# A gated FFN's activation and product, moved from SBUF to a PSUM bank

### What is the reference?

```python
def _conv_ffn(h, rows, cols, w_up, dw_w, dw_b, w_down):
    bsz, t, _ = h.shape
    z = h @ w_up                                   # 1024 -> 2 * 2816
    z = _dwconv2d(z.reshape(bsz, rows, cols, -1), dw_w, dw_b).reshape(bsz, t, -1)
    u, g = jnp.split(z, 2, axis=-1)
    return (u * jax.nn.gelu(g)) @ w_down           # 2816 -> 1024
```

### Which lines change?

Gelu writes its result into the first 256 columns of the PSUM bank from which the gate half's taps were read. The product is written over it, and both parts of the split read it there. TensorE may write the next up projection of the gate half into this bank once the low part is done, where it waited for the taps alone; the value half's bank is waited for as before. ScalarE's middle taps may overwrite their SBUF buffers once gelu has read the gate half's and the product the value half's.

```diff
+        def product_of(p):
+            return ps[:, 2 * (p % 2) + 1, 0:OWN]
...
                     if p >= 2:
-                        pe.wait_ge(ffn_tap, tapped(p - 2, s))
+                        pe.wait_ge(*((act_lo, p - 1) if s else (ffn_tap, tapped(p - 2, 0))))
                     columns(ps[:, 2 * (p % 2) + s, 0:WIN], (W_UP, s * NP + p), h2, 0, WIN).then_inc(up_mm, 1)
...
             def middle_tap(p, s):
                 a.wait_ge(up_mm, 2 * p + 2 - s)
                 if p >= 2:
-                    a.wait_ge(*((act_done, p - 1) if s else (act_lo, p - 1)))
+                    a.wait_ge(*((gelu_done, p - 1) if s else (act_done, p - 1)))
...
-                a.activation(yf[p % 2][1], yf[p % 2][1], ACT.Gelu_apprx_tanh).then_inc(gelu_done, 1)
+                a.activation(product_of(p), yf[p % 2][1], ACT.Gelu_apprx_tanh).then_inc(gelu_done, 1)
...
-                a.activation(a16[p % N_ACT][:, 0], yf[p % 2][0], ACT.Copy).then_inc(act_hi, 1)
+                a.activation(a16[p % N_ACT][:, 0], product_of(p), ACT.Copy).then_inc(act_hi, 1)
...
-                v.tensor_tensor(yf[p % 2][0], yf[p % 2][0], yf[p % 2][1], ALU.mult).then_inc(act_done, 1)
+                v.tensor_tensor(product_of(p), product_of(p), yf[p % 2][0], ALU.mult).then_inc(act_done, 1)
...
-                v.tensor_tensor(a16[p % N_ACT][:, 1], yf[p % 2][0], a16[p % N_ACT][:, 0].bitcast(F32), ALU.subtract)\
+                v.tensor_tensor(a16[p % N_ACT][:, 1], product_of(p), a16[p % N_ACT][:, 0].bitcast(F32), ALU.subtract)\
                  .then_inc(act_lo, 1)
```

### Where does the old version spend its time?

One profiled execution on the slowest core, in us unless ns is written; L12 is line 12 of the kernel. 1 busy time (PEld: TensorE's weight loads), 2 busy tenths in 40 slices (PEclk: granted clock), 3 DMA queues, 4 the chain that ended last, 5 costly groups with the idle time before them and its releaser, 6 DMA issues.

```text
span 648.8 us, 8485 instructions; the slowest of 8 cores (636.8 to 648.8 us)
## 1 busy us (share of the span) xinstructions
PE 580.9 (90%) x3110; PEld 500.2 (77%) x3110; DVE 530.3 (82%) x911; ACT 309.1 (48%) x516; POOL 315.7 (49%) x195
## 2 busy tenths in 40 slices
PE   5679999999979988889969999999999999999870
PEld 3268879969978977864856698898998988989850
DVE  1551999998977999967888768888888888888887
ACT  2133664179779876965023533433443344334330
POOL 0025788736650451140132485557556665575452
PEclk7579999899989998979979999999999999999985
DMA  8989995011332141166651452434434334344401
GB/s 238 335 264 312 280 304 168 1 66 67 131 132 95 69 127 38 66 176 203 237 177 54 141 194 99 160 117 139 136 130 137 123 131 161 118 138 135 162 2 65
DMA packets 23482, 94.53 MB, mean 146 GB/s; under 512 B 2704, under 2 KB 2832, under 8 KB 21136
## 3 DMA queue, kind: packets, MB, share of 16 engines
q1 hardware_dynamic: 22432, 90.31, 42.5%
q10 hardware_dynamic: 1008, 3.67, 1.7%
HBM read 92.92 MB, written 1.05 MB: 145 GB/s over the span
## 4 chain that ended last, share of the span: by engine, by line
DVE 44%; PE 30%; ACT 10%; DMA 6%; issue 5%; POOL 3%; SPq 1%; DVEq 0%; ACTq 0%; POOLq 0%
DVE work L1476 24%; PE ps L533 15%; DVE work L1458 7%; DMA work<-w_ada 6%; PE ps L711 5%; PE ps L673 4%; PE ps L658 3%; DVE work L1149 2%; ACT work L854 2%; POOL ring L1518 2%; ACT work L1007 2%; DVE work L1192 2%; DVE work L1182 2%; ACT work L847 2%; DVE work L1178 1%
## 5 line engine op out<-in xcount | busy, mean ns | idle before, releaser
L1518 POOL TENSOR_TENSOR ring<-work,ring 128x1024 fp32r<-128x1024 f32 x82 | 201.6, 2470 | 198.8 <-ACT ring L784 158.8
L533 PE MATMUL ps<-x,ring 128*128 128x384 f32 (+1 forms) x1344 | 249.9, 343 | 6.0 <-POOL ring L1518 4.7
L533 PEld LDWEIGHTS ps<-x,ring 128*128 128x128 f32 x1344 | 238.8, 190 | 18.5 <-POOL ring L1518 10.6
L1476 DVE SCALAR_TENSOR_TENSOR work<-ps,work 128x252 f32<-128x252 f32 (+1 forms) x352 | 167.3, 480 | 36.6 <-ACT work L1007 26.4
L533 PE MATMUL ps<-x,keep 128*128 128x260 f32 (+2 forms) x864 | 116.3, 295 | 7.6 <-DVE work L1149 6.8
L533 PEld LDWEIGHTS ps<-x,keep 128*128 128x128 f32 x864 | 113.4, 194 | 9.7 <-issue 8.8
L784 ACT ACTIVATE ring<-work 128x1024 fp32r<-128x1024 f32 x82 | 84.1, 1049 | 30.3 <-DMA work<-w_mix 19.4
L1539 POOL TENSOR_SCALAR work<-work,mod 128x260 f32<-128x260 f32 x64 | 54.5, 867 | 54.9 <-DMA work<-x_slot 54.9
L754 PE MATMUL ps<-ring,x 128*128 128x512 f32 x264 | 67.1, 404 | 8.1 <-POOL ring L1518 7.6
L754 PEld LDWEIGHTS ps<-ring,x 128*128 128x128 f32 x264 | 49.0, 192 | 24.2 <-issue 13.8
L1136 DVE SCALAR_TENSOR_TENSOR work<-ps,pars,work 128x384 f32<-128x384 f32 x100 | 55.2, 609 | 0.8
(11 more groups left out here) (148 smaller groups left out, 562.5 us busy)
## 6 DMA issues: line engine op xcount, KB each, us to landing
work<-w_up SPq DMA_DIRECT2D x44, 512.0 KB, 3.7
work<-w_ada SPq DMA_DIRECT2D x32, 512.0 KB, 10.5
work<-w_mix SPq DMA_DIRECT2D x24, 512.0 KB, 8.1
work<-w_down SPq DMA_DIRECT2D x22, 512.0 KB, 4.2
work<-x_slot SPq DMA_DIRECT2D x8, 1040.0 KB, 6.7
work<-w_ada SPq DMA_DIRECT2D x8, 1024.0 KB, 19.3
work<-gate ACTq DMA_DIRECT2D x7, 512.0 KB, 3.8
work<-rows SPq DMA_DIRECT2D x2, 1024.0 KB, 5.3
```

Source lines behind the costliest of these rows:

```text
L533: mm = pe.matmul(dst, w[:, a, k * P:(k + 1) * P], x[:, b, k, lo:lo + n], start=k == 0 and i == 0, stop=k == KT - 1 and i == 2)
L1476: v.scalar_tensor_tensor(out=part, in0=z_of(p, s)[:, dr:dr + OWN // GRID_W, at:at + w], scalar=tap_w[:, p, s, k:k + 1], in1=part, op0=ALU. ...
L1518: g.tensor_tensor(hi[:, 1], land[LAND_OF[i]], hi[:, 0].bitcast(F32), ALU.subtract)\
```

### How fast was the old version?

| what | value |
|---|---|
| time, median of 3 runs | 650.4 us |
| lowest and highest of them | 648.62 and 682.07 us |
| span of the profiled execution, core 7 (slowest) | 648.8 us |
| spans of the eight cores | 636.8 to 648.8 us |
| busy over the span: TensorE matmuls | 580.9 us (90%) |
| busy over the span: VectorE | 530.3 us (82%) |
| busy over the span: ScalarE | 309.1 us (48%) |
| busy over the span: GpSimd | 315.7 us (49%) |
| 560 to 600 us (FFN): TensorE, VectorE, GpSimd busy of 40 us | 39.37, 34.39, 24.60 us |
| the same stretch: granted TensorE clock | 1.00 |
| product L1458, x22, mean | 2129 ns |
| gelu L1013 and high part L1019, x22 each, mean | 418 ns, 418 ns |

### What was predicted before the run?

TensorE was to bound the FFN after the start's wait: 388.0 + 20 x 8.6 + 22 x 2.84 = 622.5 us (624.9 with 8.72) against 631.2 before, 6 to 9 us gained; forecast 643 us, range 637 to 650.

### Faster or slower?

New time over old: 0.9773, so faster.

| what | before | after |
|---|---|---|
| time, median | 649.5 us | 634.0 us |
| ratio after / before, 95% interval | | 0.9773 (0.9751 to 0.9795) |
| span of the profiled execution (core 7 in both) | 648.8 us | 632.0 us |
| first up projection starts | 366.02 us | 363.50 us |
| last down projection ends | 631.24 us | 614.54 us |

The kernel became 2.3% faster, some 14.7 us (13.3 to 16.2 by the interval); the ratio leaves out one disturbed run of before, of 682 us. In the profiles 14.2 us of it lie between the first up and the last down projection. The 2.5 us by which the first up projection starts earlier lie ahead of everything that was changed, and what follows the last down projection takes 17.6 and 17.5 us.

A forecast was written before the change was run, and what follows sets the result against it.

The forecast's parts named there:

- VectorE sets the pace, and its work falls to 9.8 us a pair: Steady FFN loop: VectorE sets 11.8 us a pair; one product source in PSUM cuts its work by 2.0 us.
- TensorE becomes the limit, so that only part of the 2.0 us counts: Steady FFN loop: TensorE is right behind at about 11.45 us, so some 0.35 us is gained on about 18 pairs.
- TensorE's own pace: FFN loop: up projections 8.6 us a pair (8.72 with a small weight stall), down projection 2.84 us, about 11.45 together.
- the new wait at the start: FFN start: pair 2's up projection can't begin before the low part of pair 0 ends, at 388.0 us.
- the more cautious of two sums: End of the last down projection: 624.9 us with 8.72 us of up projections a pair, against 622.5 with 8.6.
- The other side named: Product in PSUM still takes 2.4 us beside GpSimd, pair stays 11.8: about 653 us; over 2% slower got 0.04.

### Why the kernel became faster, and why the prediction of 643 us was too high

**The main cause.** The FFN goes through 22 pairs, each of 128 value and 128 gate channels, and multiplies the two halves of each. Before, this product read both its sources from SBUF on VectorE while GpSimd was splitting weight tiles, and it ended only 0.28 us after GpSimd's instruction: 2.43 us (median) instead of 0.43. With gelu's result in PSUM it has one SBUF source and takes 0.43 us in all 22 pairs. This took 2.0 us a pair from VectorE, which had set the pace at 11.8 us, and left the pace to TensorE at 11.11 us. Three runs show it. With gelu alone in PSUM and the product written to SBUF, the kernel took 629.9 us; with the product written to PSUM but both sources in SBUF, 648.4 us, as before. With everything left in SBUF but GpSimd's split cut to 64 of 1024 columns, the product took 0.43 us and the kernel 628.1 us, so that it takes both, two SBUF sources and GpSimd's instruction beside them. The Trainium skill, page "SBUF — State Buffer", section "Who interferes with whom", states such a rule: "A DVE instruction with two SBUF inputs contends with a GpSimd instruction that reads SBUF". Its section "SBUF: two separate sides" adds that the one that starts first has the shared ports for the whole instruction, and the other is held. The traces agree: before, the product that starts at 487.36 us ends at 489.81, behind a GpSimd instruction that had started first and runs to 489.52:

```profile
487.10 2.42 POOL L1518 TENSOR_TENSOR ring<-work,ring 128x1024 fp32r<-128x1024 f32 x1
```

**Right: VectorE sets the pace, and its work falls to 9.8 us a pair.** TensorE waits for nothing in the loop after, and VectorE idles 2.3 us in one of its waits alone. While it still had a backlog at the start, two products lay 391.46 - 381.71 = 9.75 us apart:

```profile
381.71 0.43 DVE L1462 TENSOR_TENSOR ps<-ps,work 128x256 f32<-128x256 f32 x1
...
391.46 0.43 DVE L1462 TENSOR_TENSOR ps<-ps,work 128x256 f32<-128x256 f32 x1
```

**Right: TensorE becomes the limit, so that only part of the 2.0 us counts.** With one tap of the convolution left out in each half, which takes 1.0 us a pair from VectorE, the kernel took 629.1 us, and even a pair whose product was still held up (2.65 us) took 11.10 us.

**The step that failed, and most of the miss: TensorE's own pace.** The prediction took 8.6 us for a pair's up projections and 2.84 us for a down projection, 11.44 us a pair. Measured after: 8.35 and 2.76 us, 11.11 a pair. Over the 20 up and 22 down projections that it counted, that is 20 x 0.25 + 22 x 0.08 = 6.8 us. Its terms were read from a loop in which TensorE was held up. In the loop before, the up projections of a pair took 499.10 - 490.14 = 8.96 us from their start to that of the down projection, though only 0.24 us of wait is listed between them:

```profile
499.10 1.16 PE L754 MATMUL ps<-ring,x 128*128 128x512 f32 x4 [0.24 <-POOL ring L1518]
```

```profile
PEld ps L533 <- POOL ring L1518: 3.9, 14, 0.5
PE ps L754 <- POOL ring L1518: 3.0, 13, 0.2
```

(Waits of TensorE's weight loads and matmuls in the kernel before, 440 to 600 us: total, times, longest.) The weight loads stood up to 0.5 us for GpSimd's tiles in the middle of the up projections, while the matmuls show as busy: their busy time had waits in it. The kernel before had a row at TensorE's own pace, ahead of the loop, where the weights lay ready:

```profile
366.02 16.94 PE L533 MATMUL ps<-x,ring 128*128 128x384 f32 x96 [1.11 <-DVE x L1434]
```

96 matmuls in 16.94 us are 8.47 us a pair, modelled end included, and nearer to 8.35 than the 8.6 that was used. The late weights were VectorE's doing as well: in the loop before, ScalarE took its part of a weight tile's split at 490.62 us, behind the high part at 489.85, which had waited 4.24 us for VectorE's product, and GpSimd's part followed at 491.74. That they vanish with VectorE's delay is shown by the run with one tap fewer in each half, where the split on GpSimd was left as it was and TensorE waited 0.2 us for it in the whole FFN (0.6 us at most on any core). How the 0.6 us a pair divides over single waits wasn't measured.

**Right in kind, mis-sized: the new wait at the start.** That the up projection of pair 2 (the third pair) must wait for the low part of pair 0 (VectorE's part of splitting the product, the last to read the PSUM bank that gelu's result now takes) was foreseen, 22.0 us after the first up projection. On core 7 it came after 21.0 us, since pair 0's product was no longer stretched either (1.77 us before, 0.43 after; it began 0.3 us later); on the other seven cores it came after 19.5 to 20.2 us. But the prediction left out the clock: on core 7, after 4.11 us of waiting, the matmuls ran at a granted clock of 0.50 at first, and 2.4 us were lost there. The wait and the clock together are 6.5 of the 6.6 us that the changed kernel's FFN takes there over 22 pairs of 11.11 us (251.0 against 244.4). The other cores waited 2.5 to 3.2 us, and six of them lost 1.5 to 1.6 us behind it, one next to nothing. With gelu alone in PSUM, which frees the bank with the product, seven cores waited 0.2 to 0.7 us and lost next to nothing behind it, and the kernel took 629.9 us, 4.1 us less than the changed one; a typical core's FFN stretch was 244.9 us against 249.0. The Trainium skill, page "TensorE: Matmul & The Clock Gate", section "What's actually happening", tells of two clocks, 1.2 and 2.4 GHz, the lower one after idling. The trace agrees: the granted clock is 0.50 right behind the wait on core 7 and 1.00 in the loop.

**The sum.** Predicted for the FFN stretch of core 7, with 8.6 us for a pair's up projections: 22.0 + 172.0 + 62.5 = 256.5 us. Measured: 251.0. The terms of the miss are -6.8 for TensorE's pace, -1.0 for the earlier end of pair 0's low part and +2.4 for the clock, -5.4 in all. The rest of the distance from 643 to 634 us is that 643 leaned to the more cautious of two sums (1.3 us of it), and some 2 us that the profiles show ahead of the FFN or that lie within the interval of the ratio.

**The other side named.** That the product would still take 2.4 us beside GpSimd happened in no product of the changed kernel.

### What carries over to other kernels?

A VectorE instruction whose time is a multiple of its like beside a running GpSimd instruction is worth a look at its sources: moving one of two from SBUF to PSUM is enough, and the result can stay where it was. When the engine that sets the pace is relieved, read the next limit from a stretch in which that engine had all its inputs ready, not from the loop in which it was held up, because waits also hide in the busy time of pipelined matmuls. A buffer that is held longer costs first where the pipeline fills, and a wait of TensorE of a few microseconds can be paid a second time in the clock behind it. Look at such a place on every core: the slowest one had a longer wait and a larger loss (4.11 and 2.4 us) than the others.

### What did the runs show of the hardware that was not expected?

- The hold-up works both ways, and depends on who comes first. In the loop before, VectorE's low part, with two SBUF sources too, started at 491.67 us, 0.07 us ahead of a GpSimd split; it took its usual 0.41 us, and the split 2.60 us. With the product in PSUM the low part has one SBUF source, and the split behind it, at 492.88 us, took 2.42 us. 22 such splits of 82, each 0.18 us shorter, are the 48 ns by which the mean of GpSimd's split fell (2470 to 2422 ns). With one tap fewer a product that started at 481.46 us got in between two splits and took 0.51 us, and the second split 2.60 us.
- The clock's loss does not follow the length of the wait. In the run with the product in PSUM and both sources in SBUF, TensorE waited 2.83 and 2.84 us at the start on cores 4 and 3. On core 4 the granted clock was 0.50 in the 3.5 us behind it and 2.8 us were lost; on core 3 it stayed at 1.00 and nothing was lost. What decides between the two was not tested. The rows of core 4, then of core 3:

```profile
374.75 11.32 PE L537 MATMUL ps<-x,ring 128*128 128x384 f32 x48 [2.83 <-DVE x L1466]
```

```profile
377.17 8.56 PE L537 MATMUL ps<-x,ring 128*128 128x384 f32 x48 [2.84 <-DVE x L1466]
```

- ScalarE's gelu took 389 ns with its result in PSUM against 418 ns in SBUF, and the high part 385 ns from PSUM against 418 ns from SBUF.
